# The first modulation by halves of its columns, V's weight by halves of its rows, and two modulation chunks inside the last product of U

### What is the reference?

```python
def modulate(h, shift, scale):
    return h * (1.0 + scale[:, None, :]) + shift[:, None, :]

def gmlp_mixer(h, w_in, ln_g, ln_b, w_s, b_s, w_out):
    B, T, _ = h.shape
    z = jax.nn.gelu(h @ w_in)
    u, v = jnp.split(z, 2, axis=-1)
    v = layer_norm(v, ln_g, ln_b)
    ...
    mixed = jnp.einsum('gts,bcsgd->bctgd', w, v) + b_s.T[:, :, None]
    out = u * mixed.reshape(B, T, SGU_WIDTH)
    return out @ w_out

def first_block(...):
    c_act = jax.nn.silu(c)
    shared = None
    for layer in range(DEPTH):
        mod = c_act @ ada_w[layer] + ada_b[layer]
        sh1, sc1, g1, sh2, sc2, g2 = jnp.split(mod, 6, axis=-1)
        h = modulate(rms_norm(x, norm_g[layer, 0]), sh1, sc1)
        ...
            y = gmlp_mixer(h, a_w_in[layer], a_ln_g[layer], ...)
        ...
        x = x + g1[:, None, :] * rms_norm(y, norm_g[layer, 1])
        h = modulate(rms_norm(x, norm_g[layer, 2]), sh2, sc2)
        y = jnp.square(jax.nn.relu(h @ ff_w_in[layer])) @ ff_w_out[layer]
        ...
```

### What does the change do?

The first modulation's batch S0 becomes two, S0X and S0, of four chunks each: S0X holds the first 512 columns of shift and of scale for all eight row tiles of `ada_w`, S0 the other 512 of each (two row tiles per load, each load made by two DMAs). Modulation and split of x go by halves too, column tiles 0 to 3 after S0X and 4 to 7 after S0. V's weight is cut anew: two loads hold the upper four row tiles (columns 0 to 511 and 512 to 1023), two the lower four. TensorE multiplies the upper ones (`v_tile`, products of 512 columns summed in four banks), with S0's four chunks between the token tiles, then the lower ones. Loads come in the order S0X, two of V, S0, two of V. ScalarE's first weight splits stand behind the first half's modulation, the splits of V's lower two loads behind the second half's. VectorE's normalisation of v now stands ahead of the gate's coefficients. Of the five chunks of the modulation S0B in this layer's mixer, two now run inside U's last product instead of around the output's first. The loads for the mix (`ws`, `bs_b`, `lng`, `lnb`) are issued at U's second load instead of V's last. The four loads of the batch S2X before the attention's weights now come after the first of these.

Left out below are the bookkeeping of semaphores per load, the forms of the two-tile batches and the banks of the small vectors.

```diff
@@ -86,15 +90,18 @@
 
 
 
-    BATCH = [(0, 0), (0, 2048), (0, 3072), (1, 0), (0, 5120), ("kv", 0), (1, 2048), (2, 0), (1, 3072), (2, 0), (1, 5120),
+
+    BATCH = [(0, 0), (0, 0), (0, 2048), (0, 3072), (1, 0), (0, 5120), ("kv", 0), (1, 2048), (2, 0), (1, 3072), (2, 0), (1, 5120),
              (2, 2048), (2, 3072), (2, 5120)]
-    S0, G0A, S0B, S1, G0B, SKV, G1A, S2X, S1B, S2, G1B, G2A, S2B, G2B = range(14)
-    CTX = 14
+    S0X, S0, G0A, S0B, S1, G0B, SKV, G1A, S2X, S1B, S2, G1B, G2A, S2B, G2B = range(15)
+    CTX = 15
     GATES = (G0A, G0B, G1A, G1B, G2A, G2B)
-    CHUNKS = [4 if b in GATES or b in (S2X, S2) else 8 for b in range(14)]
-    FIRST = [sum(CHUNKS[:b]) for b in range(15)]
-
-    PE_BATCHES = (S0, G0A, S0B, S2X, S2, G2B)
+
+    TWO_TILES = GATES + (S0X, S0)
+    CHUNKS = [4 if b in TWO_TILES or b in (S2X, S2) else 8 for b in range(15)]
+    FIRST = [sum(CHUNKS[:b]) for b in range(16)]
+
+    PE_BATCHES = (S0X, S0, G0A, S0B, S2X, S2, G2B)
 
     def condition(b):
         return int(BATCH[b][0] == 2)
@@ -119,11 +126,14 @@
 
     def ada_load():
         a = len(pl.na)
-        b = max(v for v in range(14) if FIRST[v] <= a)
+        b = max(v for v in range(15) if FIRST[v] <= a)
         w, c0 = BATCH[b]
         i = a - FIRST[b]
         w = ada_w[w].rearrange("(k p) n -> p k n", p=P)
-        if b in GATES:
+        if b in (S0X, S0):
+            c0 = 512 * (b == S0)
+            pl.a([w[:, 2 * i:2 * i + 2, 1024 * s + c0:1024 * s + c0 + 512] for s in range(2)], b)
+        elif b in GATES:
             pl.a(w[:, 2 * i:2 * i + 2, c0:c0 + 1024], b)
         else:
             i = row_tile(b, i)
@@ -137,11 +147,14 @@
     if has("gmlp"):
         M_V, M_U, M_AO = [], [], []
         for j in range(12):
-            if j == 1:
-                ada_loads(4)
-            ada_loads([0, 0, 1, 1, 1, 1, 0, 0, 4, 1, 0, 0][j])
+            ada_loads([0, 0, 4, 1, 1, 1, 1, 0, 4, 1, 0, 0][j])
             if j < 4:
-                M_V.append(pl.m(cols(I["a_w_in"][0], 1024 + 256 * j)))
+
+                wv = I["a_w_in"][0].rearrange("(k p) n -> p k n", p=P)
+                M_V.append(pl.m(wv[:, 4 * (j // 2):4 * (j // 2) + 4, 1024 + 512 * (j % 2):1536 + 512 * (j % 2)], 2 * (j // 2)))
+                if j >= 2:
+                    pl.bank[-2:] = V_BANKS[j - 2]
+                pl.turn = 2
             elif j < 8:
                 M_U.append(pl.m(cols(I["a_w_in"][0], 256 * (j - 4))))
             else:
@@ -169,11 +182,12 @@
 
     if has("ffn0"):
         ffn_loads(0)
-        ada_loads(4)
     if has("attn"):
         pl.restart()
         kv_cols = lambda j: cols(I["kv_w"], 256 * j)
-        M_KC, M_VC, M_KS = [pl.m(kv_cols(j)) for j in (0, 1, 2)]
+        M_KC = pl.m(kv_cols(0))
+        ada_loads(4)
+        M_VC, M_KS = [pl.m(kv_cols(j)) for j in (1, 2)]
         late = []
         q_cols = [(cols(I["b_w_in"][0], 256 * c), 1, CH) for c in range(4)]
         for n, (src, mids, width) in enumerate([(kv_cols(j), 1, CH) for j in (4, 3, 5)] + q_cols[0:1] +
@@ -562,6 +580,12 @@
                     else:
                         sp.wait_ge(s_mac, sum(not on_pe(b) for b in pl.ab[:k + 1]))
                 s = pl.src[n]
+                if pl.parts[n] == 2:
+
+                    to = raw[:, n % RAW, :].rearrange("p (k s n) -> p k s n", k=2, s=2)
+                    for i in range(2):
+                        sp.dma_start(to[:, :, i, :], s[i]).then_inc(raw_full[n % RAW], 16)
+                    return
                 k, w = s.shape[1], s.shape[2]
                 sp.dma_start(raw[:, n % RAW, 0:k * w].rearrange("p (k n) -> p k n", n=w), s)\
                   .then_inc(raw_full[n % RAW], 16)
@@ -570,7 +594,7 @@
             for n in range(NN):
                 if n == 2:
                     sp.dma_start(x[:, :, :], x_rows).then_inc(s_x0, 16)
-                if n == pl.nm[M_V[3]]:
+                if n == pl.nm[M_U[1]]:
                     sp.dma_start(ws[:, :, :], I["a_w_s"][0].rearrange("g t s -> t g s")).then_inc(s_gm, 16)
                     sp.dma_start(bs_b[:, :, :], I["a_b_s"][0:1].broadcast_to([P, 8, P])).then_inc(s_gm, 16)
                     sp.dma_start(lng[:, :], I["a_ln_g"][0:1].broadcast_to([P, D])).then_inc(s_gm, 16)
@@ -702,10 +726,10 @@
                     act.activation(junk[i], ctx_tm[:, i // 2, 512 * (i % 2):512 * (i % 2) + 512], ACT.Square,
                                    accum_out=ssc[:, i // 2, i % 2:i % 2 + 1]).then_inc(s_sqc, 1)
 
-            def modulate(o, c, shift, transposed, banks=X_BANKS):
-
-                act.wait_ge(s_mod, mods_done(S2 if shift == CTX else shift))
-                for kt in range(KT):
+            def modulate(o, c, shift, transposed, banks=X_BANKS, kts=range(KT)):
+
+                act.wait_ge(s_mod, mods_done(S0X if shift == S0 and kts[0] == 0 else S2 if shift == CTX else shift))
+                for kt in kts:
                     if kt % 2 == 0:
                         act.wait_ge(transposed[0], transposed[1] + kt // 2 + 1)
                     if o:
@@ -717,16 +741,18 @@
             act.wait_ge(s_const, 5)
             x_squares(-1, 0)
             x_squares(-1, 1)
-            splits(1)
+            ada_row(S0X)
+            modulate(0, A_N0, S0, (s_xT, 0), kts=range(4))
+            splits(2)
             ada_row(S0)
-            modulate(0, A_N0, S0, (s_xT, 0))
-            splits(2)
+            modulate(0, A_N0, S0, (s_xT, 0), kts=range(4, 8))
+            splits(4)
             if has("gmlp"):
-                for j in range(4):
-                    m = M_V[j]
+                for j in range(2):
+                    m = M_V[2 + j]
                     act.wait_ge(s_mm, m + 1)
-                    act.activation(v_tm[:, :, 256 * j:256 * j + 256], ps[pl.bank[pl.um[m]]][:, :].rearrange("p (t n) -> p t n", t=2),
-                                   ACT.Gelu_apprx_tanh).then_inc(s_mid, 1)
+                    for tt in range(2):
+                        act.activation(v_tm[:, tt, 512 * j:512 * j + 512], ps[V_BANKS[j][tt]][:, :], ACT.Gelu_apprx_tanh).then_inc(s_mid, 1)
                     splits(m + 4)
                 for j in range(4):
                     m = M_U[j]
@@ -1175,18 +1201,18 @@
                     if not tt and between is not None:
                         mods(between)
 
-            def split_h(o, dh, dl):
+            def split_h(o, dh, dl, kts=range(KT)):
 
                 def low(kt):
                     dve.wait_ge(s_hh, 8 * o + kt + 1)
                     dve.tensor_tensor(dl[:, kt, :], t32[:, kt, :], dh[:, kt, :], ALU.subtract).then_inc(s_h, 1)
 
-                for kt in range(KT):
+                for kt in kts:
                     dve.wait_ge(s_t, 8 * o + kt + 1)
                     dve.tensor_copy(dh[:, kt, :], t32[:, kt, :]).then_inc(s_hh, 1)
-                    if kt:
+                    if kt > kts[0]:
                         low(kt - 1)
-                low(7)
+                low(kts[-1])
 
             def gain_diag(u, c):
                 if u:
@@ -1204,6 +1230,17 @@
 
             def mods(b):
                 dve.wait_ge(s_col, b + 1)
+                if b in (S0X, S0):
+
+                    q = slice(4 * (b == S0), 4 * (b == S0) + 4)
+                    half = lambda a: a.rearrange("p (g n) -> p g n", n=8)[:, :, q]
+                    dve.tensor_tensor(half(mod[:, S0, :]), ada_sums(b), half(vec[:, BIAS[b]:BIAS[b] + 16]), ALU.add).then_inc(s_read, 1)
+                    dve.wait_ge(s_read, b + 1)
+                    c, g = COEFS[S0]
+                    dve.scalar_tensor_tensor(out=coef[:, c, q], in0=half(mod[:, S0, :])[:, 1, :], scalar=1.0,
+                                             in1=vec[:, g + q.start:g + q.stop], op0=ALU.add, op1=ALU.mult).then_inc(s_mod, 1)
+                    dve.wait_ge(s_mod, mods_done(b))
+                    return
                 n = 8 if b in GATES else 16
                 grid = lambda a: a.rearrange("p (g n) -> p g n", n=4)
                 bias = grid(vec[:, BIAS[b]:BIAS[b] + n])
@@ -1242,34 +1279,32 @@
             dve.tensor_copy(cpad[:, 1, :, 0], csil[:, 8:16]).then_inc(s_cp, 1)
             dve.tensor_copy(cpad[:, 1, :, 1], csil[:, 16:24]).then_inc(s_cp, 1)
             norm_x(0)
-            splits(1)
             vectors(1)
             dve.wait_ge(s_vec, 2)
+            mods(S0X)
+            split_h(0, hh, hl, range(4))
+            splits(2)
             mods(S0)
-            split_h(0, hh, hl)
-            splits(2)
+            split_h(0, hh, hl, range(4, 8))
+            splits(3)
             for n in range(2, 6):
                 vectors(n)
             dve.wait_ge(s_vec, 6)
             if has("gmlp"):
-                for j in range(8):
-                    splits(min(j + 4, 8))
-                    if j == 3:
-                        for b in range(2):
-                            dve.wait_ge(s_wsT, b + 1)
-                            dve.tensor_copy(wT[:, 4 * b:4 * b + 4, :], ps[b][:, :].rearrange("p (g t) -> p g t", g=4)).then_inc(s_wTc, 1)
```

(121 more changed lines are left out.)

### What did one profiled run look like?

The page is one execution under the profiler, slowest core; times in us unless marked ns, Lnnn a source line. Parts: engine busy times, 40 slices in busy tenths (PEclk is TensorE's granted clock), DMA queues, the critical chain, the costliest instruction groups (busy, mean ns, idle before and its releaser), DMA issues.

```text
span 1073.0 us, 17433 instructions
## 1 busy us (share of the span) xinstructions
PE 1031.5 (96%) x7190; PEld 908.2 (85%) x7190; DVE 792.6 (74%) x1173; ACT 532.8 (50%) x695; POOL 59.1 (6%) x77
## 2 busy tenths in 40 slices
PE   5899999999999989999999999999998999999997
PEld 2787699898887989887989889889998689999995
DVE  1458588786877987866968768672489679878796
ACT  3444454443437447775545344462744475454443
POOL 0000000000000000000620000000063000000000
PEclk9999989999999999999999999999999999999999
DMA  9996589987985998003988786804433267564510
GB/s 359 385 348 255 194 327 346 337 301 262 371 323 192 315 363 330 2 1 112 391 298 311 279 286 249 251 4 156 129 113 113 81 226 266 174 197 162 192 40 40
DMA packets 129786, 243.57 MB, mean 227 GB/s; under 512 B 6360, under 2 KB 101163, under 8 KB 122539
## 3 DMA queue, kind: packets, MB, share of 16 engines
q1 hardware_dynamic: 125200, 238.77, 63.2%
q10 hardware_dynamic: 4507, 3.69, 1.3%
HBM read 239.30 MB, written 1.05 MB: 224 GB/s over the span
## 4 chain that ended last, share of the span: by engine, by line
PE 75%; DVE 12%; DMA 4%; ACT 4%; issue 3%; SPq 1%; POOL 0%; DVEq 0%; ACTq 0%; POOLq 0%
PE bank L1795 22%; PE bank L1729 11%; PE bank L1731 11%; PE bank L1730 11%; DMA raw<-in_ada_w_dram 2%; DVE wlo L1054 2%; PE bank L1807 2%; PE bank L1649 1%; PE bank L1694 1%; PE bank L1741 1%; PE bank L1742 1%; PE bank L1743 1%; PE bank L2040 1%; DMA raw<-in_b_w_in_dram 1%; ACT whi L632 1%
## 5 line engine op out<-in xcount | busy, mean ns | idle before, releaser
L1054 DVE TENSOR_TENSOR wlo<-raw,whi 128x2048 fp32r<-128x2048 f32 x145 | 330.1, 2283 | 96.6 <-ACT whi L632 95.6
L632 ACT ACTIVATE whi<-raw 128x2048 fp32r<-128x2048 f32 x145 | 275.0, 1898 | 152.0 <-PE bank L1795 77.6
L1729 PE MATMUL bank<-hcat,whi 128*128 128x256 f32 x1096 | 312.7, 285 | 2.1 <-DVE wlo L1054 2.1
L1731 PE MATMUL bank<-hcat,wlo 128*128 128x256 f32 x1096 | 310.6, 283 | 0.0
L1730 PE MATMUL bank<-hcat,whi 128*128 128x256 f32 x1096 | 310.5, 283 | 0.0
L1729 PEld LDWEIGHTS bank<-hcat,whi 128*128 128x128 f32 x1096 | 210.6, 192 | 6.8 <-issue 2.5
L1730 PEld LDWEIGHTS bank<-hcat,whi 128*128 128x128 f32 x1096 | 210.6, 192 | 1.5
L1731 PEld LDWEIGHTS bank<-hcat,wlo 128*128 128x128 f32 x1096 | 210.6, 192 | 0.0
L1607 DVE SCALAR_TENSOR_TENSOR cvt<-ut,vec,cvt 128x189 f32<-128x189 f32 (+2 forms) x176 | 68.2, 429 | 22.0 <-ACT cvt L1020 19.6
L1795 PE MATMUL bank<-whi,fhi 128*128 128x512 f32 x240 | 77.8, 405 | 0.0
L1795 PE MATMUL bank<-whi,flo 128*128 128x512 f32 x240 | 75.4, 395 | 0.0
(11 more groups left out here) (393 smaller groups left out, 1710.9 us busy)
## 6 DMA issues: line engine op xcount, KB each, us to landing
raw<-in_ada_w_dram SPq DMA_DIRECT2D x48, 1024.0 KB, 8.7
raw<-in_ff_w_in_dram SPq DMA_DIRECT2D x32, 1024.0 KB, 7.1
raw<-in_ff_w_out_dram SPq DMA_DIRECT2D x32, 1024.0 KB, 7.1
raw<-in_w_ada_dram SPq DMA_DIRECT2D x24, 1024.0 KB, 5.9
raw<-in_w_up_dram SPq DMA_DIRECT2D x22, 1024.0 KB, 5.1
raw<-in_w_in_dram SPq DMA_DIRECT2D x12, 1024.0 KB, 5.4
raw<-in_w_down_dram SPq DMA_DIRECT2D x11, 1024.0 KB, 5.0
raw<-in_a_w_in_dram SPq DMA_DIRECT2D x8, 1024.0 KB, 11.5
```

Of the source, the lines that this page charges most:

```text
L632: act.activation(whi[:, m % SPL, 0:w], raw[:, pl.nm[m] % RAW, 0:w], ACT.Copy).then_inc(s_hi, 1)
L1054: dve.tensor_tensor(wlo[:, m % SPL, 0:w], raw[:, pl.nm[m] % RAW, 0:w], whi[:, m % SPL, 0:w], ALU.subtract).then_inc(s_lo, 1)
L1729: pe.matmul(dst, wh[:, kt, n], ah[:, kt, :], start=kt == 0, stop=False)
L1731: mm = pe.matmul(dst, wl[:, kt, n], ah[:, kt, :], start=False, stop=kt == KT - 1)
```

### How long did it take before?

| | before |
|---|---|
| median of 3 runs | 1074.66 us |
| the profiled execution | 1074.76 us |
| its span in the profile | 1073.0 us |
| TensorE busy | 1031.5 us (96%) |
| VectorE busy, ScalarE busy | 792.6 us (74%), 532.8 us (50%) |
| mean DMA rate over the span | 227 GB/s |
| DMA rate from 20 to 64 us | 364 to 419 GB/s by stretch |
| the first four chunks of the first modulation start on TensorE | 6.32, 9.21, 14.62, 17.68 us |
| the last four | 24.25, 25.64, 28.12, 30.66 us |
| first product of V starts | 35.13 us |
| granted TensorE clock from 35 to 39 us, from 39 us on | 0.57, 1.00 |
| last product of V | 57.45 to 63.40 us |

### What did the forecast say?

TensorE (96% busy) was taken to bound the kernel. V ending 11.4 us later, plus 1.0 and 1.85 in U, less 1.14 and about 1, gave +12, taken as 11.3: 1086 us, 8 times in 10 between 1079 and 1091.

### Faster or slower?

The kernel now needs 1.2% more time.

| | before | after |
|---|---|---|
| median | 1073.99 us (4 runs, 1073.18 to 1075.03) | 1086.93 us (4 runs, 1085.64 to 1090.57) |
| ratio, 95% interval | | 1.0124 (1.0106 to 1.0143) |
| span of the profiled execution | 1073.0 us | 1088.8 us |
| mean granted TensorE clock in it | 0.990 | 0.977 |
| TensorE busy in it | 1031.5 us | 1036.0 us |

The change costs 12.9 us, 1.2%. The profiled execution of after, 1090.57 us, is the slowest of its four, so its span is some 3 us further from that of before than the medians are; what follows reads places and waits from it, and takes the size of the loss from the medians.

What follows compares the result with a forecast made beforehand.

Steps and rivals of the forecast that it cites:

- The start of the first product: V's first product: starts near 33.3 us, 1.8 us earlier than before, behind coefficients, four modulations, and high and low splits.
- The bubble before the third product: Before V's lower products: TensorE waits 6.9 us for coefficients, four modulations, one high and one low split.
- Lower products 11.8, vector transposes and one chunk 1.9: V ends near 74.8: End of V: these terms after the restart put V's end 11.4 us later than the 63.40 us before.
- The low clock: V's upper products and the restart at its lower ones: 2 us more each; the total was cut as it may cost less.
- its sum of 12: Whole kernel: V's delay plus U's added chunks, less the wait and queue gains, gives +12 us; 11.3 was taken.
- one chunk more and two inside U's last product: In U: one chunk more costs 1.0 us, the two inside the last product 1.85 us.
- a wait and some of VectorE's queue: In U: earlier normalisation of v gives back a 1.14 us wait and about 1 us of VectorE's queue.
- The other side: V's weights split before modulations need ScalarE: V starts near 28 us, no bubble, about 1071 us; faster by over 0.2%: 0.08.

### Why was the prediction right in its sum, and where a step missed?

1086 us was forecast, 1086.93 measured; as a step from the kernel before, 11.3 us was forecast and 12.9 measured. The mechanism was forecast too: V's splits wait behind the modulations. One stretch was read wrongly, and that the sum came so close is in part luck.

**The main cause.** The change started V's products after half of the modulation, but left the splits of V's weights behind the modulation in the other engines' programs. TensorE waited 6.7, 6.5 and 2.6 us for low splits (VectorE's half of the splitting of V's weight), 15.8 us in all, where before it waited for none. With the three splits moved ahead and everything else of the change kept, the kernel took 1070.95 us instead of 1086.93, and 0.9972 (0.9948 to 0.9996) of the time before. The order of the splits is therefore the whole of the loss and a little more. In the profiled executions V ends at 78.50 us with the change and at 61.29 with the splits moved ahead, and the mixer's first output product starts at 124.56 and 107.36.

**The start of the first product.** It was forecast at 33.3 us, only 1.8 us earlier than before, since ScalarE's split of V's first weight waits behind the first half's modulation; the trace has 33.31 us. With this split alone moved ahead, the kernel took 1080.74 us, 6.2 us less.

**The bubble before the third product.** V's lower weight is split only behind the second half's modulation; for this the forecast counted a wait of 6.9 us and a start at 59.1. The trace has 6.54 us and 58.88. With this split alone moved ahead the wait was 1.5 us and V ended 6.3 us earlier, though the median fell by only 2.2 us, to 1084.77. ScalarE stood idle for 15.93 us before the second half's modulation (32.7 to 48.6). With the split alone moved ahead, it runs at 38.85 us, as the weight lands: for about 10 us of the idle time the operand was there. The Trainium skill, page "PSUM — Partial Sum Buffer", section "Engine vs sequencer instructions", says that the queues of ScalarE and VectorE are strictly first in, first out. The trace agrees: none of these splits passed the instruction ahead of it.

**The step that missed: "Lower products 11.8, vector transposes and one chunk 1.9: V ends near 74.8".** It counted 1.9 us between the third and the fourth product and 5.9 us for the fourth; the trace has 5.5 us (66.68 to 72.20) and 6.3 us, and V ends at 78.50. The forecast followed ScalarE's order and took VectorE's low splits to come right behind the high ones. But VectorE makes its copies of the small vectors first, and these wait for transposes that TensorE makes after the third product. VectorE stood idle for 7.99 us there, and TensorE then waited 2.6 us and restarted slowly: the chunk took 1.93 us against 1.06 without the wait, the next matmuls 0.43 us against 0.23. With the one low split moved ahead of the copies, the kernel took 1082.02 us, 4.9 us less. This stretch came out 4.0 us longer than forecast, what stood ahead of it 0.3 us shorter, so the forecast for the end of V, 74.8 us, was 3.7 us too low.

**The low clock.** The forecast counted 2 us for each of two restarts at the low clock and then took 0.7 us off its sum of 12, as this might cost less. The traces do not bear that out: V's first product took 8.55 us (33.31 to 41.86) and the third 7.8, where 7.9 was counted for each, and the fourth, which also began at the low clock, took 6.3 us against 5.9.

**Behind V.** By its terms the forecast had +0.7 us net on the way to the output product: one chunk more and two inside U's last product, less a wait and some of VectorE's queue. It was 1.3 us (46.06 against 44.78). That the two chunks inside U's last product lie on the path was right: taken out again, this stretch was 2.0 us shorter, though the median, 1086.29 us, does not show it.

From there to the end the forecast had nothing. The changed kernel's profiled execution, the slowest of its four, gave back 0.6 us (+16.4 us at the output product, +15.8 at the end). In the profiled executions of the six other kernels that start from it, 3.1 to 7.7 us was given back. With only the four loads of batch S2X put back ahead of the attention's first weight, at 1085.8 us, it was from +16.3 to +11.0 us. Three parts of that can be placed against the kernel before: about 1.4 us over the first FFN, 0.8 at its end, and 1.3 from there to the second FFN, where the kernel before had one more stretch at the low clock (granted clock 0.50 from 398 to 400 us). The first two are also in the traces of the changed kernel and of the kernel with all three splits moved, at 2.0 us together in each. Why the first FFN runs a little faster stays open.

So the sum came out close by luck: 3.7 us too little up to V's end and 0.6 behind it stand against some 3.5 us given back behind the mixer. The 3.5 is an estimate from 16.4 us late at the output product, in the one profiled execution, and 12.9 us in the medians.

**The other side.** As the strongest way to a faster kernel the forecast named the case that V's weights are split before the modulations need ScalarE, with about 1071 us. The changed kernel does not do that; made to do it, it took 1070.95 us.

### What carries over to other kernels?

When a product is moved forward, move all that feeds it in the programs of the other engines: each engine works in the order of its program, so it may idle while its operand is at hand (here about 10 of 16 us) because the next instruction in its program waits for something else. Read each engine's own program from the product backwards, the second feeder too: here the order of ScalarE was seen and that of VectorE was not. A wait costs more than its length when the clock is low after it: with the wait of 2.6 us gone, the first output product started 4.1 us earlier (120.50 us instead of 124.56).

### What did the runs show of the hardware that was not expected?

Equal waits did not bring equal clocks. Ahead of the third product TensorE waited 1.54 us in the kernel with only the third weight's split moved, and 1.54 us in the one with all three moved, but the granted clocks behind these waits were 0.50 and 1.00. The rows have that order:

```profile
53.70:57.00 3.30, 3.30 (x9) 2.62 (x8) 1.03 (x4) 2.95 (x2) 0.00 (x0) 0.50 1.08 344
```
```profile
47.50:51.00 3.50, 3.29 (x14) 2.49 (x15) 2.73 (x9) 3.48 (x5) 0.00 (x0) 1.00 1.04 375
```

Nine matmuls against fourteen in about the same time. Runs of one kernel also differ by it: the ten of the kernel with all splits early lie between 1068.22 us at a mean granted clock of 0.991 and 1076.33 at 0.986. Steps of 2 us, such as the chunks in U or the loads of S2X, are better read from the traces than from the medians of four or five runs.
